# Mixture-of-experts stage: the last pieces of gate and up in another order, indices earlier, loop turned

**Profiler page.** How to read it: one execution, slowest core, us unless ns; L and a number is a source line. 1 busy time by engine, 2 the same in 40 slices (tenths; PEclk the granted TensorE clock), 3 DMA queues, 4 the chain that set the end, 5 groups by cost and what they waited for, 6 DMA issues and landing times.

```text
span 1305.2 us, 16528 instructions
## 1 busy us (share of the span) xinstructions
PE 1224.0 (94%) x5885; PEld 849.5 (65%) x5885; DVE 734.5 (56%) x1072; ACT 670.9 (51%) x968; POOL 144.7 (11%) x228
## 2 busy tenths in 40 slices
PE   9989999999889998999899899989989988989996
PEld 7767888888666876843387673347875326768432
DVE  4866555556886888800288860048983017888001
ACT  5676544446895685710278550048763016867102
POOL 0400000000550693000000000000000000000000
PEclk9999999999999998999999899999989999989999
DMA  9805953412818798799999999999999999999996
GB/s 333 315 6 206 357 180 119 133 50 65 304 44 316 297 359 360 294 373 426 419 426 425 427 370 416 428 418 426 427 419 336 427 427 417 427 427 390 371 427 253
DMA packets 62358, 425.45 MB, mean 326 GB/s; under 512 B 4881, under 2 KB 12220, under 8 KB 37708
## 3 DMA queue, kind: packets, MB, share of 16 engines
q1 hardware_dynamic: 59744, 416.47, 79.0%
q0 software_dynamic: 2224, 6.85, 2.3%
q10 hardware_dynamic: 316, 1.07, 0.2%
HBM read 419.13 MB, written 5.24 MB: 325 GB/s over the span
## 4 chain that ended last, share of the span: by engine, by line
PE 52%; DMA 8%; issue 7%; DVE 3%; ACT 2%; POOL 0%; DVEq 0%; ACTq 0%; SPq 0%; POOLq 0%
PE bank L880 14%; PE bank L939 12%; PE bank L940 12%; PE bank L941 11%; DMA ring<-in_od_e_down_dram 7%; DVE flat L1929 1%; ACT w_hi L1321 1%; PE bank L831 1%; DVE w_lo L1896 1%; DMA flat<-in_od_router_dram 0%; DMA out_dram<-h,idx_t 0%; PE bank L797 0%; PE bank L789 0%; PE bank L1149 0%; PE bank L1158 0%
## 5 line engine op out<-in xcount | busy, mean ns | idle before, releaser
L1896 DVE TENSOR_TENSOR w_lo<-ring,w_hi 128x1024 fp32r<-128x1024 f32 x272 | 325.8, 1226 | 82.2 <-ACT w_hi L1321 71.8
L1321 ACT ACTIVATE w_hi<-ring 128x1024 fp32r<-128x1024 f32 x272 | 283.6, 1060 | 77.3 <-PE bank L941 65.0
L880 PE MATMUL bank<-ring,flat 128*64 128x512 f32 x1472 | 307.3, 570 | 15.9 <-DMA ring<-in_od_e_down_dram 13.1
L939 PE MATMUL bank<-w_hi,hT_hi 128*128 128x512 f32 (+3 forms) x728 | 281.8, 387 | 17.1 <-DVE w_lo L1896 10.2
L941 PE MATMUL bank<-w_lo,hT_hi 128*128 128x512 f32 (+3 forms) x728 | 278.0, 382 | 0.0
L940 PE MATMUL bank<-w_hi,hT_lo 128*128 128x512 f32 (+3 forms) x728 | 278.0, 382 | 0.0
L880 PEld LDWEIGHTS bank<-ring,flat 128*64 128x64 f32 x1472 | 99.3, 135 | 207.0 <-issue 163.8
L1998 DVE TENSOR_TENSOR w_lo<-ring,w_hi 128x1024 fp32r<-128x1024 f32 (+3 forms) x124 | 140.5, 1143 | 83.9 <-ACT w_hi L1418 83.7
L939 PEld LDWEIGHTS bank<-w_hi,hT_hi 128*128 128x128 f32 x728 | 138.0, 190 | 49.0 <-DVE w_lo L1896 19.4
L1418 ACT ACTIVATE w_hi<-ring 128x1024 fp32r<-128x1024 f32 (+3 forms) x124 | 121.0, 988 | 79.7 <-PE bank L941 79.5
L941 PEld LDWEIGHTS bank<-w_lo,hT_hi 128*128 128x128 f32 x728 | 138.0, 190 | 26.4
(11 more groups left out here) (363 smaller groups left out, 1102.4 us busy)
## 6 DMA issues: line engine op xcount, KB each, us to landing
ring<-in_od_e_gate_dram SPq DMA_DIRECT2D x64, 1792.0 KB, 15.5
ring<-in_od_e_up_dram SPq DMA_DIRECT2D x64, 1792.0 KB, 18.7
ring<-in_od_e_down_dram SPq DMA_DIRECT2D x64, 1792.0 KB, 23.3
ring<-in_ev_w_gate_dram SPq DMA_DIRECT2D x5, 2048.0 KB, 9.1
ring<-in_ev_w_up_dram SPq DMA_DIRECT2D x5, 2048.0 KB, 13.3
ring<-in_ev_w_down_dram SPq DMA_DIRECT2D x5, 2048.0 KB, 7.9
ring<-in_ev_w_in_dram SPq DMA_DIRECT2D x8, 512.0 KB, 9.0
ring<-in_ev_w_in_dram SPq DMA_DIRECT2D x2, 2048.0 KB, 15.5
```

Of the source, the lines that this page charges most:

```text
L880: mm = pe.matmul(dst[g * CAP_N:(g + 1) * CAP_N, 0:n], left, rights[g], start=first, stop=final)
L939: pe.matmul(dst, hi, whi, start=first, stop=False)
L1321: act.activation(e_hi_at[place_of(q)], eights(e_quarter(q)), ACT.Copy).then_inc(hi_ready, 1)
L1896: dve.tensor_tensor(e_lo_at[place_of(q)], eights(e_quarter(q)), e_hi_at[place_of(q)].bitcast(F32), ALU.subtract).then_inc(lo_ready, 1)
```

**Timings so far.**

| what | value |
|---|---|
| median of three runs | 1305.45 us (1301.01 to 1306.45) |
| the profiled execution, own time | 1307.04 us |
| its span | 1305.2 us |
| PE, DVE, ACT busy | 1224.0, 734.5, 670.9 us |
| DMA moved | 425.45 MB, mean 326 GB/s |
| granted TensorE clock, mean | 0.981 of full |

**Task.**

```python
def swiglu(h, w_gate, w_up, w_down):
    return (jax.nn.silu(h @ w_gate) * (h @ w_up)) @ w_down

def moe_swiglu(h, router, e_gate, e_up, e_down):
    ...
    top_vals, top_idx = lax.top_k(logits, TOP_K)
    w = jax.nn.softmax(top_vals, axis=-1)
    gates = jnp.einsum("nk,nke->ne", w, jax.nn.one_hot(top_idx, N_EXPERTS, dtype=jnp.float32)).astype(h.dtype)
    out = jnp.zeros_like(xt)
    for e in range(N_EXPERTS):
        out = out + gates[:, e:e + 1] * swiglu(xt, e_gate[e], e_up[e], e_down[e])
    return out.reshape(b, s, d)
```

**Modification.** Three things. The 14 units of the last two pieces of gate (quarters 21 to 27) and of up (49 to 55) are taken in the order 0, 3, 4, 1, 5, 2, 6 of their seven quarters, so that banks 0 to 4 end with one quarter each and banks 5 and 6 with the last; the first turn moves ahead of the last quarter of up, and VectorE takes a bank's product before the next split. The one-hot, place and indices of the narrow slot move from quarters 20, 24 and 26 to 14, 18 and 21. The loop over pairs becomes a wide slot, then a loop of narrow and wide, then a narrow slot, on TensorE, ScalarE and VectorE; with it ScalarE splits the first two quarters of the next wide slot before it reads the narrow result, and the two small loads and four splits behind the last slot go. (`upto` builds the values waited for.)

```diff
+def quarter_order():
+    order = list(range(3 * E_KIND * E_UNITS // 2))
+    for first in (21, 49):
+        order[first:first + 7] = [first + i for i in (0, 3, 4, 1, 5, 2, 6)]
+    return order
+def units_at(n):
+    return [2 * E_ORDER[n] + m for m in range(2)]
+def piece_at(n):
+    return max(units_at(n)) // E_UNITS
+def last_use(i):
+    return max(n for n in range(len(E_ORDER)) for u in units_at(n) if u // E_UNITS == i)
+def ended_banks(kind, n):
+    i0 = 0 if kind == "gate" else E_KIND
+    uses = lambda b: [m for m in range(len(E_ORDER)) for u in units_at(m)
+                      if u % E_UNITS == b and i0 <= u // E_UNITS < i0 + E_KIND]
+    return [b for b in range(E_UNITS) if max(uses(b)) == n]
 ...
-            for i in range(2):
-                sp.wait_ge(n_used, last * E_PIECES + (E_PIECES - E_RING + i + 1))
-                sp.dma_start(e_ring(i)[:, 0:CAP_N], a["od_e_gate"][0, 0, 0:P, 0:CAP_N]).then_inc(e_arrived[i], 16)
 ... TensorE, wide:
-                    if q == down0:
-                        pe.wait_ge(e_silu, s * E_UNITS + E_UNITS)
+                    if n == down0 - 1:
+                        pe.wait_ge(e_silu, upto(s, E_UNITS, E_UNITS))
                         turn(0)
 ...
-                    if q == 24:
-                        pe.wait_ge(slot_ready, s * 2 + 2)
+                    if n == 18:
+                        pe.wait_ge(slot_ready, upto(s, 2, 2))
                         place()
 ...
-            with pe.Fori(0, over + PAIRS) as s:
-                wide(s)
-                narrow(s)
+            last = over + (PAIRS - 1)
+            wide((None, 0))
+            with pe.Fori(0, last) as u:
+                narrow((u, 0))
+                wide((u, 1))
+            narrow((last, 0))
 ... ScalarE, narrow (before and after it reads the narrow result):
+                if after:
+                    for n in range(2):
+                        split(after, n)
 ...
                 next_pair_taken(s, 1)
-                for q in range(AHEAD):
-                    split(s, 1, q)
+                if after:
+                    for n in range(2, AHEAD):
+                        split(after, n)
 ... VectorE, wide:
-                    if q + AHEAD < EQ:
-                        split(s, 0, q + AHEAD)
-                    ended = ended_units("up", q)
+                    ended = ended_banks("up", n)
+                    if n + AHEAD < EQ and not ended:
+                        split(s, n + AHEAD)
                     if ended:
 ...
+                    if n == down0 - 2:
+                        turned(0)
+                    if n + AHEAD < EQ and ended:
+                        split(s, n + AHEAD)
-                    if q == 20:
+                    if n == 14:
 ...
-                    if q == 26:
+                    if n == 21:
                         placed_again(s, 0)
                         take_halves_placed()
-                    if q == down0 - 1:
-                        turned(0)
```

More of the change, by code:

```diff
@@ L208, in unit_of, with new_piece, ended_by @@
     return "down", k, d
[L211 to L229, removed]
+def quarter_order():
[3 more added lines that the diff above has]
+    return order
+E_ORDER = quarter_order()
+def units_at(n):
+    return [2 * E_ORDER[n] + m for m in range(2)]
+def piece_at(n):
+    return max(units_at(n)) // E_UNITS
+def new_piece(n):
+    return n == 0 or piece_at(n) > max(piece_at(m) for m in range(n))
+def last_use(i):
[5 more added lines that the diff above has]
+    return [b for b in range(E_UNITS) if max(uses(b)) == n]
+def ended_by(kind, n):
+    return sum(len(ended_banks(kind, m)) for m in range(n + 1))
 def place_of(q):
@@ L612, in e_ring, with e_quarter, upto @@
             return ring_flat[:, i % E_RING * E_PIECE:(i % E_RING + 1) * E_PIECE]
-        def e_quarter(q):
-            at = q * QUARTER % (E_RING * E_PIECE)
+        def e_quarter(n):
+            at = E_ORDER[n] * QUARTER % (E_RING * E_PIECE)
             return ring_flat[:, at:at + QUARTER]
+        def upto(s, each, more):
+            loop, fixed = s
+            return each * fixed + more if loop is None else loop * each + (each * fixed + more)
         def piece_arrived(i):
@@ L623, in split_of_piece @@
         def split_of_piece(i):
-            return NQ + last_quarter(i) + 1
+            return NQ + last_use(i) + 1
         block = ctx.enter_context(nc.Block())
@@ L809, in out, with quarter @@
                 return bank[b][:, :].rearrange("p (a n) -> p a n", a=4)
[L811 to L816, removed]
+            def quarter(s, n):
+                pe.wait_ge(lo_ready, upto(s, EQ, NQ + n + 1))
+                for m, u in enumerate(units_at(n)):
+                    wh, wl = (at[place_of(n)][:, 4 * m:4 * m + 4, :] for at in (e_hi_at, e_lo_at))
+                    kind, k, b = unit_of(u)
                     if kind == "down":
@@ L821, in quarter @@
                         mm = three(out((G_BANK if kind == "gate" else U_BANK)[b]), hT_hi[:, k, 0:CAP], hT_lo[:, k, 0:CAP],
-                                   wh, wl, k == 0, k == KD - 1)
+                                   wh, wl, k == 0, b in ended_banks(kind, n))
                 mm.then_inc(quarter_used, 1)
@@ L826, in turn @@
                 def turn(g):
-                    pe.wait_ge(e_hidden, s * E_UNITS + (4 if g == 0 else E_UNITS))
+                    pe.wait_ge(e_hidden, upto(s, E_UNITS, 4 if g < 3 else E_UNITS))
                     for b in range(4):
@@ L836, in wide @@
                 down0 = 2 * up0
[L837 to L847, removed]
-                    if q == down0:
-                        pe.wait_ge(e_silu, s * E_UNITS + E_UNITS)
-                        turn(0)
[L851 to L856, removed]
-                    if q == 24:
-                        pe.wait_ge(slot_ready, s * 2 + 2)
+                for n in range(EQ):
+                    if n in (0, 2):
+                        pe.wait_ge(e_lo, upto(s, 2, n // 2 + 1))
+                    if n == 3:
+                        pe.wait_ge(gate_taken, upto(s, 2, 1))
+                    if n == up0:
+                        pe.wait_ge(idx_ready, upto(s, 2, 2))
+                    if up0 <= n < up0 + 4:
+                        pe.wait_ge(e_silu, upto(s, E_UNITS, min(2 * (n - up0) + 1, E_UNITS - 1)))
+                    if n == down0 - 1:
+                        pe.wait_ge(e_silu, upto(s, E_UNITS, E_UNITS))
+                        turn(0)
+                    if n >= down0 and (n - down0) % 4 == 0:
+                        pe.wait_ge(e_aT_lo, upto(s, 7, (n - down0) // 4 + 1))
+                    quarter(s, n)
+                    if n >= down0 and (n - down0) % 4 == 1 and n + 4 < EQ:
+                        turn((n - down0) // 4 + 1)
+                    if n == 18:
+                        pe.wait_ge(slot_ready, upto(s, 2, 2))
                         place()
-                    if q == 72:
-                        pe.wait_ge(gathered, s * 32 + 16)
+                    if n == 72:
+                        pe.wait_ge(gathered, upto(s, 32, 16))
                         for b in range(4):
@@ L868, in turn @@
                 def turn(g):
-                    pe.wait_ge(n_hidden, s * 4 + (2 if g == 0 else 4))
+                    pe.wait_ge(n_hidden, upto(s, 4, 2 if g == 0 else 4))
                     first, tiles = N_TURNS[g]
@@ L883, in here @@
                 def here(i):
-                    pe.wait_ge(e_arrived[i % E_RING], s * (2 * TURNS) + (TURNS + piece_arrived(i)))
-                pe.wait_ge(n_rows, s + 1)
+                    pe.wait_ge(e_arrived[i % E_RING], upto(s, 2 * TURNS, TURNS + piece_arrived(i)))
+                pe.wait_ge(n_rows, upto(s, 1, 1))
                 for i in range(2 * E_KIND):
@@ L890, in narrow @@
                     if i == E_KIND:
-                        pe.wait_ge(y_ready, s * 2 + 1)
-                        pe.wait_ge(idx_ready, s * 2 + 3)
+                        pe.wait_ge(y_ready, upto(s, 2, 1))
+                        pe.wait_ge(idx_ready, upto(s, 2, 3))
                     w = e_ring(i).rearrange("p (m g) -> p g m", g=2)
@@ L901, in narrow @@
                     if i == 5:
-                        pe.wait_ge(slot_ready, s * 2 + 3)
+                        pe.wait_ge(slot_ready, upto(s, 2, 3))
                         place()
                 turn(0)
-                pe.wait_ge(n_hidden, s * 4 + 3)
+                pe.wait_ge(n_hidden, upto(s, 4, 3))
                 for k in range(2 * HALF_K):
@@ L910, in narrow @@
                     if k % 8 == 0:
-                        pe.wait_ge(n_actT_ready, s * 4 + (k // 8 + 1))
+                        pe.wait_ge(n_actT_ready, upto(s, 4, k // 8 + 1))
                     left = n_actT[:, k // 2 * P + k % 2 * CAP_N:k // 2 * P + (k % 2 + 1) * CAP_N]
@@ L920, in narrow @@
                     if k == 20:
-                        pe.wait_ge(gathered, s * 32 + 32)
+                        pe.wait_ge(gathered, upto(s, 32, 32))
                         turn_rows()
```

(129 more changed lines are left out.)

**Predicted.** TensorE and the DMA take turns as the limit; TensorE's savings in wide experts count up to about 6 us a pair. Idle time, clock and indices gave about 4.5 us a pair, 4 x 4.5 = 18 us: 1288 us, range 1279 to 1300.

**Effect.** Run time went down by 1.4%.

| | before | after |
|---|---|---|
| median (range, runs) | 1303.23 us (1300.67 to 1306.45, 4) | 1285.52 us (1284.74 to 1287.15, 4) |
| ratio after / before | | 0.9864, 95% interval 0.9835 to 0.9894 |
| profiled execution, span | 1307.04 us, 1305.2 us | 1284.88 us, 1283.0 us |
| granted clock, mean | 0.981 | 0.988 |

The kernel became 1.4% faster, 17.7 us by the medians. The windows of the last pair after the change answer to the earlier trace rows; the same work stands about 20 us earlier on the clock of the span. Columns as there.

A forecast was written before the change was run, and what follows sets the result against it.

The forecast's parts named there:

- The bound: Wide experts: TensorE savings count fully up to about 6 us a pair, where the DMA pauses, and nothing beyond.
- The sum of a pair: Idle time 2 to 3 us, clock 1 to 2 us and indices 1.2 us: about 4.5 us a pair.
- The idle time: Between up and down, TensorE's 4.9 us idle would shrink by 2 to 3 us, leaving 2 to 3 us.
- The clock term: Between up and down, the clock at 0.83 of full costs matmuls 1 to 2 us, which would be saved.
- The new order ends one bank a quarter: In the new order one bank ends a quarter instead of two; 2 to 3 us of 4.9 us stay idle.
- VectorE falls behind: Product plus split need 1.97 us on VectorE against about 1.4 us of TensorE a quarter, so it still lags.
- The indices: Earlier indices should remove the 1.3 us wait at up's first quarter in three of four pairs; counted as 1.2 us.
- The turned loop: The turned loop and two earlier splits are worth under 1 us a pair, since the next piece lands only then.
- The strongest way to slower: Splits queue behind products and pieces are held longer; at 2 us a pair more than saved, 1314 us; slower: chance 0.04.
- The longer hold of two pieces: Pieces 6 and 14 are held three quarters longer, so that TensorE and the DMA could both wait.

**Why the prediction was right in its size and wrong in its carrier.**

The main cause: the first transposes of gate times up (the first turn) moved ahead of the last quarter of up, and with them the two steps that follow on ScalarE and VectorE. Before, TensorE had nothing left to do while these made the high and low parts of the turned block; it waited 12.2 us for the low part over four pairs, and a stretch at the lower clock followed. Now about 1.4 us of up matmuls cover that chain, the low part no longer queues behind VectorE's last two products, and the wait is 2.1 us. Moving the turn (with the products ahead of the splits) alone in the kernel before gave 1291.18 us, ratio 0.9895; putting the turn back, with the splits ahead of the products, in the changed kernel gave 1297.36 us, ratio 0.9935, against 0.9864 with all; and putting only the splits ahead of the products again cost nothing (1284.70 us, 0.9851).

- **The bound (what TensorE saves in a wide slot counts in full up to some 6 us a pair, since the DMA pauses there; behind that the DMA decides).** Right in kind, wrong as a size for each pair. The DMA's shortfall against 427 GB/s between 420 and 1260 us fell from 57.1 to 35.6 us, and these 21.5 us are nearly the 22.2 us between the two traced executions. But of the 6.7, 6.3 and 5.3 us that the wide slots of pairs 2 to 4 saved, only 5.6, 4.0 and 2.5 us stayed: 1.2 to 2.9 us a pair came back behind the wide slot. The first pair gave 9.5 us, above the bound, where the DMA of the kernel before had fallen short most (18.5 us from 500 to 580 us). The Trainium skill (Perfetto Trace Analysis, Roofline) says that a core alone is bounded by its 16 DMA engines at about 435 GB/s; the traces agree, with 424 to 431 GB/s in undisturbed stretches before and after.
- **The sum of a pair (2 to 3 us of idle time, 1 to 2 us of clock, 1.2 us of indices, 4.5 us in all).** The idle time was mis-sized: 4.9 became 1.5 us in the last pair, a saving of 3.4. (The middles of the three terms add up to about 5.2, too, not to 4.5.) The clock term was right: before, the matmuls behind the wait started 0.43 instead of 0.23 us apart, eight of them in pair 2, 8 x 0.20 = 1.6 us, and after the change none did there. The measured three add up to about 6.3 us a wide slot, near the 6.7 of pair 2. That four times 4.5, 18 us, came out near the 17.7 measured is partly luck: the wide slots saved more than the sum allowed, the time that came back behind them had no term, and no pair gained 4.5 us (9.5, 5.6, 4.0 and 2.5).
- **"The new order ends one bank a quarter" as what removes the idle time.** This step failed: the order is not what carries the gain, and the prediction's text left the moved turn out. With the plain order put back alone the ratio was 0.988 instead of 0.9864, within the intervals, though the turn then waited 9.9 instead of 3.5 us for its products in all. What the order spares is that wait and the lower clock behind it, which came back in two of the four pairs. The prediction was right that VectorE falls behind (19.92 us busy of 20), and wrong that the lag must stay on TensorE's path.
- **The indices, 1.2 us a pair.** The wait went, as said. With the indices alone put at their old quarters it returned (3.3 us in three pairs) and the ratio was 0.9865: worth nothing that these runs can measure.
- **The turned loop, under 1 us a pair.** Right: with the old loop put back the ratio was 0.9861. Underneath, two waits stand in for each other: the turned loop brings 9.4 us of new pauses where TensorE goes from wide to narrow, and with the old loop the wait for pieces of down was 16.6 instead of 7.4 us.
- **The strongest way to slower (splits behind the products, pieces held longer).** Did not happen: with the splits ahead of the products again nothing changed (ratio 0.9851), and TensorE's wait for splits was 9.1 us in three pairs either way. The longer hold of two pieces was not tried by itself, but with the plain order, which gives them back at the old times, the kernel was not faster.

What stays open: how the remaining 0.3% divide among the order, the indices and the loop. Each put back alone lies within the intervals, and the parts do not add: the turn alone brings 1.05%, all but the turn 0.65%, together 1.36%. Where those 0.65% come from was not shown, and in the kernel before the turn was not moved without the products ahead of the splits, nor these without the turn.

**What to carry to other kernels.**

Where an engine makes a block that two other engines must work on before it can go on, issue that block one step of independent work early: one quarter of 1.4 us left 0.34 of a wait of 3.05 us (pair 2). The moved turn also brought the block's low part ahead of two products, 1.4 us, in VectorE's queue; the two were not tried apart. A saving on TensorE counts only until the stream of weights is the limit, so read the pauses of the DMA first: they say how much can be won. And a wait that vanishes from one line of the trace may only have changed its name: with the loop turned, 9.4 us of new pauses and 7.4 us of waits for pieces of down took the place of 16.6 us of such waits, at the same time for the kernel.

**What the runs showed of the hardware.**

With the loop turned, TensorE paused twice at the first matmuls of the narrow slot wherever the loop went round (pairs 2 and 3; the slot after the first wide one and the last narrow slot, both reached without going round, have no such pause). TensorE's timeline of the changed kernel:

```profile
762.75 4.52 PE L905 MATMUL bank<-ring,flat 128*64 128x512 f32 x12 [2.24 <-issue]
769.10 16.44 PE L905 MATMUL bank<-ring,flat 128*64 128x256 f32 x84 [1.83 <-issue]
...
976.34 2.92 PE L905 MATMUL bank<-ring,flat 128*64 128x512 f32 x12 [2.46 <-issue]
982.10 18.09 PE L905 MATMUL bank<-ring,flat 128*64 128x256 f32 x84 [2.84 <-issue]
```

That is 4.1 and 5.3 us for a turn of the loop; with the loop put back no wait named issue is among TensorE's in the narrow slots. The second of them is seen elsewhere, too: in the stretch from 980 to 1000 us the granted clock was 0.91 and the DMA moved 350 GB/s. The wait view names no cause. The Trainium skill (Runtime: NRT & Kernel Launch, Instruction fetch mechanics) says that a taken branch to a target outside the fetched window stops the engine until its instructions are loaded; place and kind of the pauses fit that. The traces show a little more: in the 25 us behind a wide slot a DMA queue named instruction (q8) moved two packets (0.03 MB) in pairs 2 and 3 and one in pairs 1 and 4, and with the old loop put back one in each pair, but two or three behind the narrow slots where that loop goes round. No run here shows that TensorE waited for these packets.
